# Taps on two DMA queues, w_out behind them, and the first tile of the output projection cut into parts between the steps of the SSM gate

### What does this kernel compute?

```python
def s5_mixer(u, ...):                 # the SSM branch, 256 columns
    ...                               # y: recurrence over the sequence
    g = jax.nn.gelu(y)
    return g * jax.nn.sigmoid(g @ w_glu + b_glu)

def reference(...):
    a = mla_attention(...)            # 512 columns
    g = spatial_gating(...)           # 256 columns
    s = s5_mixer(...)                 # 256 columns
    mix = jnp.concatenate([rms_norm(a, gm[:512]), rms_norm(g, gm[512:768]), rms_norm(s, gm[768:])], axis=-1)
    h = h + mix @ w_out
    h = h + hierarchical_moe(rms_norm(h, ln2), ...)
    ...
```

### Which lines change?

`spread_taps` issues the eight tap transfers on two queues, four on SyncE's and four on ScalarE's, and SyncE issues all four `w_out` loads after the taps have landed, in the order of blocks 4, 6, 2, 0 (the load of blocks 0 and 1 stood in the next stage). For that `w_glu`, `keep`, `wsT`, `dT`, `dg` and `SIG` get other addresses, and the small loads and constants of the next stage wait for the spatial gating's products. Tile 0's attention part of `mix` is normed and transposed ahead of the gate, its spatial part between the gate's two halves; the products of blocks 4, 5 and 2, 3 stand behind the gate, those of 0, 1 and of the SSM blocks 6, 7 after `sT`. Blocks 0 and 1 of `w_out` are split behind gelu. The diff, cut to its core:

```diff
+
+        def spread_taps(eng, a):
+
+            eng.wait_ge(s["stt_zero"], 1)
+            eng.wait_ge(s["sfrom_dve"], 6)
+            for j in range(a, LC, 2):
+                r = (LC - 1 - j) * C
+                eng.dma_start(TT[r:r + C, :, j * C:], Kt[:, :, 0:(LC - j) * C]).then_inc(s["stt_loaded"], 16)
...
             load_x(sp, 0)
-            sp.wait_ge(s["sx_loaded"], 16 * LC)
+            spread_taps(sp, 0)
+            sp.wait_ge(s["stt_loaded"], 16 * LC)
+            load_wout(sp, 4)
+            load_wout(sp, 6)
             load_wout(sp, 2)
-            sp.wait_ge(s["sturned_psum"], 4)
-            load_wout(sp, 4)
-            sp.wait_ge(s["sfrom_dve"], 2)
-            load_wout(sp, 6)
+            sp.wait_ge(s["sturned_psum"], 6)
+            load_wout(sp, 0)
...
-            act.wait_ge(s["sfrom_dve"], 6)
-            for j in range(LC):
-                r = (LC - 1 - j) * C
-                act.dma_start(TT[r:r + C, :, j * C:], Kt[:, :, 0:(LC - j) * C]).then_inc(s["stt_loaded"], 16)
+            spread_taps(act, 1)
             act.wait_ge(s["sstate_psum"], 2)
             for k in range(4, KD):
                 high_wout(act, k).then_inc(s["sw_hi"], 1)
             store_y(act, 0, 1)
+
+            link(act, "dmix_ss", act.activation(junk[:, 0:512], O[:, 0, :], ACT.Square, accum_out=stat[:, 0:1]))
+            act.activation(stat[:, 6:7], stat[:, 0:1], ACT.Sqrt, bias=eps, scale=1.0 / 512).then_inc(s["dmix_rms"], 1)
             store_y(act, 1, 1)
-            for k in range(2, 4):
+            for k in (2, 3):
                 high_wout(act, k).then_inc(s["sw_hi"], 1)
+            act.wait_ge(s["dmix_tr"], 1)
+            act.activation(mixT_hi[0][:, 0:512], PS[:, 0, :], ACT.Copy).then_inc(s["dmixT_hi"], 1)
+            act.wait_ge(s["smixed"], SGG)
+            link(act, "dmix_ss", act.activation(junk[:, 512:768], ZG[:, 0, 0:SG], ACT.Square, accum_out=stat[:, 1:2]))
+            act.activation(stat[:, 7:8], stat[:, 1:2], ACT.Sqrt, bias=eps, scale=1.0 / 256).then_inc(s["dmix_rms"], 1)
             for f in range(2):
                 act.wait_ge(s["syt_loaded%d" % f], 16)
                 act.activation(GT[:, f, :], GT[:, f, :], ACT.Gelu_apprx_tanh).then_inc(s["sgt_sig"], 1)
+            for k in (0, 1):
+                high_wout(act, k).then_inc(s["sw_hi"], 1)
+            act.activation(junk[:, 0:512], O[:, 1, :], ACT.Square, accum_out=stat[:, 3:4])
+            act.activation(junk[:, 512:768], ZG[:, 1, 0:SG], ACT.Square, accum_out=stat[:, 4:5])
+            act.wait_ge(s["dmix_tr"], 2)
+            act.activation(mixT_hi[0][:, 512:768], PS[:, 1, 0:256], ACT.Copy).then_inc(s["dmixT_hi"], 1)
-            for m in range(2):
-                act.wait_ge(s["sout_psum"], m + 5)
-                act.activation(SIG[:, m, :].rearrange("p (b n) -> p b n", b=2), PS[:, 4 + 2 * m:6 + 2 * m, :], ACT.Sigmoid,
-                               bias=bg[:, m:m + 1]).then_inc(s["sgt_sig"], 1)
+            act.wait_ge(s["sout_psum"], 5)
+            act.activation(SIG[:, 0, :].rearrange("p (b n) -> p b n", b=2), PS[:, 5:7, :], ACT.Sigmoid, bias=bg[:, 0:1]).then_inc(s["sgt_sig"], 1)
+            act.wait_ge(s["sout_psum"], 6)
+            for b, bank in ((0, 7), (1, 2)):
+                act.activation(SIG[:, 1, b * 512:(b + 1) * 512], PS[:, bank, :], ACT.Sigmoid, bias=bg[:, 1:2]).then_inc(s["sgt_sig"], 1)
...
+            LOW = {k: n + 1 for n, k in enumerate((4, 5, 6, 7, 2, 3, 0, 1))}
+
+            def low(k):
+                dve.wait_ge(s["sw_hi"], LOW[k])
+                low_wout(dve, k).then_inc(s["sw_lo"], 1)
+
+            def norm_part(n):
+
+                dve.wait_ge(s["dmix_rms"], n + 1)
+                link(dve, "sdve", dve.reciprocal(stat[:, 20 + n:21 + n], stat[:, 6 + n:7 + n]))
+                if n == 0:
+                    dve.tensor_scalar(mixn[0][:, 0:512], O[:, 0, :], stat[:, 20:21], None, ALU.mult).then_inc(s["dmixn"], 1)
+                else:
+                    dve.tensor_scalar(mixn[0][:, 512:768], ZG[:, 0, 0:SG], stat[:, 21:22], None, ALU.mult).then_inc(s["dmixn"], 1)
+
+            def low_part(n):
+                dve.wait_ge(s["dmixT_hi"], n + 1)
+                c = (slice(0, 512), slice(512, 768))[n]
+                dve.tensor_tensor(mixT_lo[0][:, c], PS[:, n, 0:(512, 256)[n]], mixT_hi[0][:, c].bitcast(fp32), ALU.subtract).then_inc(s["dmixT"], 1)
+
-                for k in range(4 + 2 * h, 6 + 2 * h):
-                    dve.wait_ge(s["sw_hi"], k - 3)
-                    low_wout(dve, k).then_inc(s["sw_lo"], 1)
-
...
+                if h == 0:
+                    for k in range(4, 7):
+                        low(k)
+
+            norm_part(0)
+            mix_up(0)
+            mix_up(1)
+            mix_up(2)
+            mix_up(3)
+            low_part(0)
+            low(7)
+            norm_part(1)
+            low(2)
+            low(3)
+            low_part(1)
+            low(0)
+            low(1)
             for m, k0, k1 in ((0, 0, NC), (1, 0, NC // 2), (1, NC // 2, NC)):
-                dve.wait_ge(s["sgt_sig"], m + 3)
...
+        def flip_part(pe, ks, bank, at):
+            for n, k in enumerate(ks):
+                last = pe.transpose(PS[:, bank, at + n * P:at + (n + 1) * P], mixn[0][:, k * P:(k + 1) * P], ident[:, :])
+            last.then_inc(s["dmix_tr"], 1)
+
+        def out_part(pe, ks, low):
+
+            pe.wait_ge(s["sw_lo"], low)
+            for b in range(2):
+                for k in ks:
+                    hi, lo = [m[0][:, k * P:(k + 1) * P] for m in (mixT_hi, mixT_lo)]
+                    c = slice(b * 512, (b + 1) * 512)
+                    pe.matmul(PS[:, 3 + b, :], hi, wout_hi[:, k, c], start=k == 4, stop=False)
+                    pe.matmul(PS[:, 3 + b, :], hi, wout_lo[:, k, c], start=False, stop=False)
+                    last = pe.matmul(PS[:, 3 + b, :], lo, wout_hi[:, k, c], start=False, stop=k == 7)
+                if k == 7:
+                    last.then_inc(s[("dh0_psum", "dh_psum")[b]], 1)
...
+            pe.wait_ge(s["smixed"], 1)
+            pe.wait_ge(s["dmixn"], 1)
+            flip_part(pe, (0, 1, 2, 3), 0, 0)
             pe.wait_ge(s["sx1_y"], 5)
-            for f in range(2):
+
+            def gate(f):
                 pe.wait_ge(s["sgt_sig"], f + 1)
-                for m in range(2):
-                    for b in range(2):
-                        last = pe.matmul(PS[:, 4 + 2 * m + b, :], wglu[:, f, m * P:(m + 1) * P], GT[:, f, b * 512:(b + 1) * 512],
-                                         start=f == 0, stop=f == 1)
-                    if f == 1:
+                if f == 0:
+                    pe.wait_ge(s["smixed"], 3)
+                for m, b, bank in ((0, 0, 5), (0, 1, 6), (1, 0, 7), (1, 1, 2)):
+                    last = pe.matmul(PS[:, bank, :], wglu[:, f, m * P:(m + 1) * P], GT[:, f, b * 512:(b + 1) * 512],
+                                     start=f == 0, stop=f == 1)
+                    if f == 1 and b == 1:
                         last.then_inc(s["sout_psum"], 1)
-
+            gate(0)
+            pe.wait_ge(s["smixed"], SGG)
+            pe.wait_ge(s["dmixn"], 2)
+            flip_part(pe, (4, 5), 1, 0)
+            gate(1)
+            pe.wait_ge(s["dmixT"], 2)
+            out_part(pe, (4, 5), 2)
+            out_part(pe, (2, 3), 6)
...
             sp.dma_start(ln2b, row_bcast(ln2)).then_inc(s["dln2b_loaded"], 16)
+            sp.wait_ge(s["sout_psum"], 4)
...
             for t in range(NT):
                 sp.dma_start(h[:, t, :], x[t * P:(t + 1) * P, :]).then_inc(s["dx_loaded%d" % t], 16)
-                if t == 1:
-                    sp.wait_ge(s["sout_psum"], 6)
-                    load_wout(sp, 0)
+            sp.wait_ge(s["sout_psum"], 6)
             for t in range(NT):
                 sp.dma_start(ptile[t], p[t * P:(t + 1) * P, :]).then_inc(s["dp_loaded"], 16)
...
-            mix_squares(0)
-            mix_high(0)
-            for k in range(2):
-                high_wout(act, k).then_inc(s["dw_hi"], 1)
-            act.wait_ge(s["dmixn"], 1)
+            act.wait_ge(s["ds_tr"], 1)
+            link(act, "dmix_ss", act.activation(junk[:, 768:1024], PS[:, 2, 0:256], ACT.Square, accum_out=stat[:, 2:3]))
+            act.activation(stat[:, 8:9], stat[:, 2:3], ACT.Sqrt, bias=eps, scale=1.0 / 256).then_inc(s["dmix_rms"], 1)
+            act.wait_ge(s["dmixn"], 3)
             mix_squares(1)
+            act.wait_ge(s["dmix_tr"], 3)
+            act.activation(mixT_hi[0][:, 768:1024], PS[:, 1, 256:512], ACT.Copy).then_inc(s["dmixT_hi"], 1)
...
-            mix_norm(0)
-            mix_out(0)
-            for k in range(2):
-                dve.wait_ge(s["dw_hi"], k + 1)
-                low_wout(dve, k).then_inc(s["dw_lo"], 1)
+            dve.wait_ge(s["dmix_rms"], 3)
+            lk(dve.reciprocal(stat[:, 22:23], stat[:, 8:9]))
+            dve.tensor_scalar(mixn[0][:, 768:1024], PS[:, 2, 0:256], stat[:, 22:23], None, ALU.mult).then_inc(s["dmixn"], 1)
             mix_norm(1)
```

(80 more changed lines are left out.)

### Where does the old version spend its time?

The page is one execution under the profiler, slowest core; times in us unless marked ns, Lnnn a source line. Parts: engine busy times, 40 slices in busy tenths (PEclk is TensorE's granted clock), DMA queues, the critical chain, the costliest instruction groups (busy, mean ns, idle before and its releaser), DMA issues.

```text
span 1138.9 us, 13514 instructions
## 1 busy us (share of the span) xinstructions
PE 1019.3 (90%) x4782; PEld 740.4 (65%) x4782; DVE 694.3 (61%) x1107; ACT 505.5 (44%) x723; POOL 320.2 (28%) x496
## 2 busy tenths in 40 slices
PE   7999999987998998669999858999999999987997
PEld 4555555544776766537778626787777777755885
DVE  0222222245778777764666547888888888864663
ACT  1332323234343333244222237878887888751111
POOL 0123333341739993100011032232222233110000
PEclk9999999997999999898999979999999999997999
DMA  9100000001000002663000677999999999774521
GB/s 348 34 24 23 24 24 5 5 5 20 21 19 1 1 2 73 152 202 142 28 29 38 228 264 243 354 369 360 356 358 363 362 367 375 266 266 178 189 88 56
DMA packets 72171, 178.27 MB, mean 157 GB/s; under 512 B 22707, under 2 KB 30966, under 8 KB 72086
## 3 DMA queue, kind: packets, MB, share of 16 engines
q1 hardware_dynamic: 54528, 155.14, 38.5%
q0 software_dynamic: 9776, 16.94, 4.0%
q10 hardware_dynamic: 7798, 5.31, 1.8%
HBM read 162.46 MB, written 31.07 MB: 170 GB/s over the span
## 4 chain that ended last, share of the span: by engine, by line
PE 33%; DMA 14%; DVE 7%; issue 3%; ACT 3%; ACTq 1%; POOL 0%; SPq 0%; POOLq 0%; DVEq 0%
DMA RQKV<-in_w_dram 8%; PE PS L1807 4%; PE PS L1805 4%; PE PS L1806 3%; PE PS L2060 3%; PE PS L2061 3%; PE PS L2062 3%; PE PS L1534 2%; PE PS L1536 2%; PE PS L1535 2%; DMA y_scratch<-R,sm 2%; PE PS L1800 1%; DMA R<-in_w_dram 1%; PE PS L1502 1%; ACT RQKV_r L1216 1%
## 5 line engine op out<-in xcount | busy, mean ns | idle before, releaser
L460 PE MATMUL PS<-R 128*128 128x480 f32 x336 | 138.9, 566 | 0.0
L1675 POOL DMA_INDIRECT y_scratch<-R,sm x32 | 47.5, 1484 | 225.0 <-ACT R L1692 201.6
L460 PEld LDWEIGHTS PS<-R 128*128 128x128 f32 x336 | 62.7, 190 | 65.8 <-issue 65.8
L747 ACT ACTIVATE R<-PS,small 128x128 f32<-128x128 f32 (+7 forms) x64 | 47.4, 741 | 113.8 <-DVE small L765 104.1
L817 PE MATMUL PS<-RQKV 96*128 96x512 f32 (+3 forms) x192 | 74.6, 499 | 2.1 <-PEq L80 2.1
L842 PE MATMUL PS<-RQKV,R 128*128 128x128 f32 x576 | 75.2, 276 | 1.2 <-DVE R L793 1.2
L1807 PE MATMUL PS<-R_r 128*128 128x512 f32 x192 | 75.8, 395 | 0.0
L1807 PE MATMUL PS<-RQKV_r,R_r 128*128 128x512 f32 x192 | 75.1, 391 | 0.0
L842 PEld LDWEIGHTS PS<-RQKV,R 128*128 128x128 f32 x576 | 69.6, 192 | 1.5 <-issue 1.4
L190 POOL TENSOR_TENSOR R<-R,small 128x768 f32<-128x768 f32 x15 | 27.2, 1812 | 150.0 <-DVE R L399 149.4
L1806 PE MATMUL PS<-RQKV_r 128*128 128x512 f32 x168 | 65.6, 390 | 0.0
(11 more groups left out here) (397 smaller groups left out, 2508.9 us busy)
## 6 DMA issues: line engine op xcount, KB each, us to landing
RQKV<-in_w_dram SPq DMA_DIRECT2D x84, 512.0 KB, 7.7
R<-in_w_dram SPq DMA_DIRECT2D x44, 512.0 KB, 6.7
RQKV<-in_w_dram SPq DMA_DIRECT2D x21, 1024.0 KB, 14.6
R<-in_w_dram SPq DMA_DIRECT2D x11, 1024.0 KB, 14.5
R<-in_x_dram SPq DMA_DIRECT2D x16, 512.0 KB, 6.4
RQKV<-y_scratch SPq DMA_DIRECT2D x16, 512.0 KB, 5.4
R<-in_w_in_dram SPq DMA_DIRECT2D x8, 720.0 KB, 11.0
R<-in_w_out_dram SPq DMA_DIRECT2D x4, 1024.0 KB, 9.4
```

The lines of the kernel that those rows point to most:

```text
L460: last = pe.matmul(zp[c], xT[t % 2][:, k * P:(k + 1) * P], win[:, k, c * ZC:(c + 1) * ZC], start=k == 0, stop=k == KD - 1)
```

### How fast was the old version?

| | before |
|---|---|
| median of three executions | 1143.89 us |
| the profiled execution | 1140.48 us |
| its span | 1138.9 us |
| TensorE matmul busy | 1019.3 us (90%) |
| VectorE busy | 694.3 us (61%) |
| ScalarE busy | 505.5 us (44%) |
| mean granted TensorE clock | 0.967 of full |

### Faster or slower?

The kernel needs nearly the same time, 0.41% less.

| | before | after |
|---|---|---|
| median of 20 executions each | 1144.15 us | 1138.96 us |
| ratio, 95% interval | | 0.9959 (0.9941 to 0.9976) |
| the profiled execution | 1140.48 us | 1137.45 us |

The change makes the kernel faster by 0.41%, which is 4.7 us of 1144.15 (2.7 to 6.8 by the interval).

A forecast was written before the change was run, and what follows sets the result against it. The prediction took a chain of waits to set the end where the change acts: taps 2.7 us, sT some 0.4 us, tile 1's products 6.7 us earlier; only the last was subtracted, 1143.9 - 6.7, about 1137 us, range 1132 to 1141.5.

### Why was the prediction right in its sum, and where a step missed?

The forecast was 1137 us, 6.7 to 6.9 us under the kernel before. Measured were 1138.96 us and a gain of 0.41%, 4.7 us (2.7 to 6.8).

**The main cause of the gain** is that two of the first tile's three parts of `mix` are now normed, turned and split, and 24 of the tile's 48 matmuls started, before the SSM branch's result is there, instead of behind it. Tile 1's products start at 523.38 us instead of 530.58 in the profiled executions. With these parts alone, the taps as before beside three weight loads, the stretch from the second copy of Y to the end of tile 7 took 143.05 us instead of 146.55; with the whole change 142.86. No run separates the early norms and splits from the early matmuls.

The 24 early matmuls are not all hidden: TensorE is at them until 510.87, so that it turns the SSM part 2.48 us later than before (508.39). More than that comes back behind it, as only this part is left to be normed, turned and split: the next product follows after 2.46 us (at 513.33) instead of 7.93 (at 516.32). And the first of tile 0's products, which ran at a granted clock of 0.52 before (516.3 to 521.0 us), now run at 1.00 (505.0 to 510.9).

**The taps.** The forecast had them land near 469 us, after which GpSimd's product X2, done at 474.14, would end TensorE's wait, 2.7 us earlier than before. This held: the loads behind them were issued at 468.18, and the products began at 474.14. But only 1.7 us of the 2.7 were left at the second copy of Y, since the products now began while TensorE still ran at its lower pace (granted clock 0.50), which ended near 479.2 us, and near 479.8 before: 5.1 us at that pace instead of 3.0. Moved alone, the taps shortened the stretch from the first state product to the second copy of Y by 1.61 us, and 0.78 us was left at the end of tile 7.

**The gate.** The forecast had it start 1.3 us earlier and the SSM result 0.4 us earlier. Measured were 0.55 and 0.10 us. With the taps moved alone the gate did start 1.43 us earlier, counted from the first state product (0.48 us so counted in the change). In the change ScalarE's new work (a copy, a square and a root, 493.13 to 494.34) stands on the chain of waits ahead of gelu and takes up most of what the taps give; so earlier taps mostly make room. Where four weight loads stood beside the taps instead of behind them, the products with the taps began 19.1 us after the first tap's issue instead of 14.3 (474.14 - 459.84), the stretch from the first state product to the second copy of Y grew from 28.80 us before the change to 31.07, and the gain of the parts was all but gone (0.17 us at the end of tile 7).

**Tile 0.** The forecast walked through the queues to an end of tile 0's products near 519.4 us and a start of tile 1's near 523.5. Measured were 519.3 and 523.38. It had also seen that tile 1's operand, once ready long before its use, now has to be waited for.

**The step that failed** is the forecast's claim that what tile 1 starts earlier, the rest of the kernel should keep. TensorE stands still for 2.84 us ahead of tile 1's products, and when they start the granted clock is 0.54 for 3.7 us, the lower of its two levels (1.2 and 2.4 GHz) for nearly all of it. From its first product to tile 2's transposes, tile 1 takes 7.15 us instead of 5.44. Of the 7.2 us by which tile 1 starts earlier, 5.5 were left at those transposes (530.53 against 536.02) and 5.4 at the end of tile 7. That this is the wait's doing is shown: with twelve idle matmuls in the wait the clock stayed at 1.00, tile 1 took 5.56 us to the same place, and the stretch from the second copy of Y to the end of tile 7 took 141.38 us instead of 142.86; with the wait gone by a move in TensorE's order it was 5.56 us too. The Trainium skill says of this, in "TensorE: Matmul & The Clock Gate", section "What's actually happening", that "the default state is throttled, and activity releases the throttle"; the trace agrees, 0.54 behind the wait and 1.00 with the wait filled. The kernel before paid for a wait too, with the slow first products of tile 0, and the forecast counted its end without asking what the new wait would cost.

**A reading that was off.** The forecast let tile 1's products wait for tile 0's sum until 530.2 us before the change. TensorE was at tile 0's own products until 530.58, so the start of tile 1 gained 7.2 us and not 6.7. This half microsecond stands against the 1.7 us that the slow products cost, and to that extent it is luck that the forecast came so near.

**The rest of the difference**, between the 5.4 us at the end of tile 7 and the timed gain, is not settled. In the two profiled executions the lead is still 5.3 us at 752.6 us (757.9 before), among the experts, and 3.2 us at the end of the span; between them both chains go through loads of expert weights. Single executions of the changed kernel lay between 1136.62 and 1145.86 us, and no run isolated that stage.

**What was still to be had.** With tile 1's transposes moved ahead of tile 0's last twelve products, the wait was gone and the stretch from the second copy of Y to the end of tile 7 took 140.02 us instead of 142.86. The kernel took 0.9931 of the time before (0.9903 to 0.9959), which overlaps the 0.9941 to 0.9976 of the change.

### What carries over to other kernels?

When work is moved into an engine's idle time, look for the wait that it leaves at the seam: here the next tile's operand, which used to be ready early, was split only at 521.41 to 522.63 us, the sum that frees the next products stood behind that split on VectorE (522.55 to 523.24), and one move in TensorE's queue took the wait away. Price a wait on TensorE with the slow matmuls that may follow it: 2.84 us of standing still cost some 1.6 us more behind it (7.15 us against 5.56). Earlier data for an engine whose queue has been given new work is no gain in itself, only room for that work; and a change of two parts is best read by the distances between marks that every variant has, since the whole time could not tell either part alone from no change (0.9985 for both, with intervals that hold 1).

### What did the runs show of the hardware?

Here small transfers landed later the more large ones stood beside them. Eight tap transfers (576 KB together) on one queue beside three 1 MB loads let the products start 16.3 us after the first issue, with four loads beside them 19.1 us; on two queues with no weight load beside them they had landed 8.3 us after it. The Trainium skill ("DMA: Bandwidth & Descriptors", section "Issuing engines are not separate DMA queues") says that transfers from different engines run on the same 16 DMA engines and interleave there, and the trace agrees: the loads were on SyncE's queue, the taps on ScalarE's, and with a fourth load on SyncE's the taps came 2.8 us later. How much of the 8 us is the second queue's, and how much the empty DMA engines', no run here separates; the issue of the eight took 10.67 us on one queue before, and of four each 5.3 us on two. With the eight on one queue beside three loads in another kernel, their issue took 7.56 us, and they landed no earlier, 16.5 us after the first issue.

TensorE's clock does not fall behind every wait: from 510.9 to 513.3 us the changed kernel's TensorE was busy for 0.73 of 2.4 us, and the products after it ran at a granted clock of 1.00. And the same 64 state products took 7.41 us in four of the seven profiled executions (a granted clock of 1.00 in the kernel before) and 9.04 in three (0.81 with the parts alone), so one trace's lower-clock stretch is not every execution's.
